# Modulation sums by transposes; mask and row maximum in one instruction; the forget gate's query term inside the score product

### What is the reference?

```python
# even: 8 heads in a window of 128 with a sink and a slope per head, and 8 heads with a forget gate
logits = logits - slopes * dist                       # window heads
logits = where(valid, logits, -inf)
p = softmax(concatenate([logits, sink]))[..., :-1]

logits = einsum(q_i, k) * scale + c_i[..., :, None] - cum[:, :, None, :]   # forget-gate heads
logits = where(pos[None, :] <= t[:, None], logits, -inf)                   # (without c in odd)
p = softmax(logits)

# odd: 8 heads as the last without the gate ("mla"), 8 over the selected keys with slopes ("dsa")

# second block, 2 layers x 9 rows of 1024
mod = c_act @ ada_w[layer] + ada_b[layer]
```

### Which lines change?

In the loops of the dense feed-forward layers the sum of a turn over the partitions is made by eight transposes of `ADC` into two banks of PSUM and one reduction by VectorE over 1024 columns, in place of eight products with a column of ones. In attention one `tensor_tensor_reduce` for each block of queries writes the negated masked logits and their minimum; it stands in place of the mask's one or two passes, the maximum and, in window heads, the minimum with the sink. The exponential takes a scale of -1 and waits for each block by itself. The slope's inverse moves into the scale of Q, the selection mask takes in the causal one, and the forget gate's query term becomes eight rows in Q (made by GpSimd) against rows of ones in K, in place of the tile `CTOK`.

```diff
+            if plan[0].kind == "even":
+                pool.wait_ge(S("fold"), N_FOLD)
+                pool.wait_ge(S("ct"), 1)
+                gmul(QF[HD + 32:HD + 40, :, :], bc(ID[0:8, 0:8].unsqueeze(2), (8, 8, T)),
+                     bc(CT[0:8, :].unsqueeze(1), (8, 8, T)), ALU.mult).then_inc(S("fox_rows"), 1)
...
                     if u >= 2:
-                        pe.wait_ge(S("logits"), u - 1)
+                        pe.wait_ge(S("logits"), 2 * (u - 1))
+                    if w.kind == "fox" and w.h == 0:
+                        pe.wait_ge(S("fox_rows"), 2)
...
-                pe.wait_ge(S("ct"), 1)
                 pe.wait_ge(S("cols"), ROW_TILES)
-                for t in range(TT):
-                    ins = nc.tensor.transpose(PS[:, 4, 8 * t:8 * t + 8], CT[0:8, t * P:(t + 1) * P], ID[0:8, 0:8])
-                ins.then_inc(S("ct_ps"), 1)
-                pe.wait_ge(S("ctok"), 1)
...
-                        mod_sums(turn + j // 5, PS[:, 6, 0:AW // P])
+                        sums_by_token(turn + j // 5)
...
+            def sums_by_token(turn):
+
+                pe.wait_ge(S("mod_acc"), TURN * (turn + 1))
+                pe.wait_ge(S("mod_out"), turn)
+                for m in range(AW // P):
+                    ins = nc.tensor.transpose(PS[:, 6 + m // 4, m % 4 * P:(m % 4 + 1) * P], ADC[:, m * P:(m + 1) * P], ID)
                 ins.then_inc(S("mod_ps"), 1)
...
-                        f(w.q, q_, ACT.Copy, scale=w.scale).then_inc(S("qk"), 1)
+                        f(w.q, q_, ACT.Copy, scale=CON[:, C_QSC + i // 2:C_QSC + i // 2 + 1]).then_inc(S("qk"), 1)
...
-                        act.wait_ge(S("nm"), u + 1)
                         if u >= 2:
                             act.wait_ge(S("pt_ps"), u - 1)
                         if w.kind == "window":
+                            act.wait_ge(S("logits"), 2 * (u + 1))
                             c(f(ES[:, b, :], NM[:, b, :], ACT.Exp, bias=SINK[:, w.h:w.h + 1]))
                         for t, (c0, c1) in enumerate(BLK):
-                            f(PB[:, b, c0:c1], LG[:, b, c0:c1], ACT.Exp, bias=NM[:, b, t:t + 1],
+                            act.wait_ge(S("logits"), 2 * u + t + 1)
+                            f(PB[:, b, c0:c1], LG[:, b, c0:c1], ACT.Exp, scale=-1.0, bias=NM[:, b, t:t + 1],
                               accum_out=SM[:, b, t:t + 1]).then_inc(S("p"), 1)
...
                         if w.kind == "window":
-                            stt(lg, CON[:, C_NEGW:C_NEGW + MW], slope, s, ALU.mult, ALU.add).then_inc(S("logits"), 1)
+                            bias, scale, bound = CON[:, C_NEGW:C_NEGW + MW], -slope, NSINK[:, w.h:w.h + 1]
                         elif w.kind == "dsa":
-                            stt(lg, CON[:, C_NEGC:C_NEGC + MW], slope, s, ALU.mult, ALU.add).then_inc(S("logits"), 1)
-                            dve.wait_ge(S("logits"), u + 1)
-                            c(tt(lg, lg, SELM, ALU.add))
-                        elif w.kind == "mla":
-                            tt(lg, s, CON[:, C_CAUS:C_CAUS + MW], ALU.add).then_inc(S("logits"), 1)
+                            bias, scale, bound = SELM, -slope, 3.0e38
                         else:
-                            for t, (c0, c1) in enumerate(BLK):
-                                ins = stt(lg[:, c0:c1], s[:, c0:c1], CTOK[:, t, w.h:w.h + 1],
-                                          CON[:, C_CAUS + c0:C_CAUS + c1], ALU.add, ALU.add)
...
-                        dve.wait_ge(S("logits"), u + 1)
+                            bias, scale, bound = CON[:, C_CAUS:C_CAUS + MW], -1.0, 3.0e38
                         for t, (c0, c1) in enumerate(BLK):
-                            ins = V.tensor_reduce(NM[:, b, t:t + 1], lg[:, c0:c1], AX.X, ALU.max, negate=True)
-                            if t == 0 or w.kind == "window":
-                                c(ins)
-                        if w.kind == "window":
-                            ins = ts(NM[:, b, :], NM[:, b, :], NSINK[:, w.h:w.h + 1], None, ALU.min)
-                        ins.then_inc(S("nm"), 1)
+                            V.tensor_tensor_reduce(lg[:, c0:c1], s[:, c0:c1], bias[:, c0:c1], scale, bound,
+                                                   ALU.add, ALU.min, NM[:, b, t:t + 1]).then_inc(S("logits"), 1)
...
-                V.memset(KF[HD:P, :, :], 0.0)
+                V.memset(KF[HD:HD + 32, :, :], 0.0)
+                V.memset(KF[HD + 32:P, :, :], 1.0)
...
+                        c(tt(SELM, SELM, CON[:, C_NEGC:C_NEGC + MW], ALU.add))
...
-                        mod_out(turn + j // 5 - 1, PS[:, 6, 0:AW // P])
+                        done = turn + j // 5 - 1
+                        dve.wait_ge(S("mod_ps"), done + 1)
+                        c(V.tensor_reduce(M8[:, 0:AW // P], PS[:, 6:8, :].rearrange("p b (m n) -> p (b m) n", n=P),
+                                          AX.X, ALU.add))
+                        mod_out(done, M8[:, 0:AW // P])
```

More of the change, by code:

```diff
@@ L74 @@
 HYB_SPANS = [(1024, 1792), (1792, 2560), (4096, 4624), (2560, 3328), (3328, 4096), (0, 768), (768, 1024)]
-C_ID, C_NEGW, C_NEGC, C_CAUS, C_TRIT, C_BD, C_COS, C_SIN, C_TIE, NCONST = np.cumsum(
-    [0, 128, MW, MW, MW, MW, 128, 32, 32, 16]).tolist()
+C_ID, C_NEGW, C_NEGC, C_CAUS, C_TRIT, C_BD, C_COS, C_SIN, C_TIE, C_QSC, NCONST = np.cumsum(
+    [0, 128, MW, MW, MW, MW, 128, 32, 32, 16, 4]).tolist()
 C_TRI, C_IOTA, C_EID, C_RANK, C_SLOT, C_IOTA2, C_SLOT2, C_FOLD, NALL = np.cumsum(
@@ L151, in constants @@
     c[:, C_TIE:C_TIE + 16] = 16 - np.arange(16)
+    c[:, C_QSC:C_QSC + 4] = HD ** -0.5 * 2.0 ** (2 * np.arange(4)[None, :] + p[:, None] // HD + 1)
     c[:, C_TRI:C_TRI + P] = (p[:, None] < p[None, :]) + 0.5 * np.eye(P)
@@ L1130, in mod_sums @@
                     ins = mm(dst[:, m:m + 1], ADC[:, m * P:(m + 1) * P], ONES[:, 0:1], start=True, stop=True)
+                ins.then_inc(S("mod_ps"), 1)
+            def sums_by_token(turn):
[3 more added lines that the diff above has]
+                    ins = nc.tensor.transpose(PS[:, 6 + m // 4, m % 4 * P:(m % 4 + 1) * P], ADC[:, m * P:(m + 1) * P], ID)
                 ins.then_inc(S("mod_ps"), 1)
@@ L1796, in copies @@
                         act.wait_ge(S("scores"), r.ub + (7 if i == 8 else 8 if i == 10 else i - 2))
-                        f(w.q, q_, ACT.Copy, scale=w.scale).then_inc(S("qk"), 1)
+                        f(w.q, q_, ACT.Copy, scale=CON[:, C_QSC + (i - 8) // 2:C_QSC + (i - 8) // 2 + 1])\
+                            .then_inc(S("qk"), 1)
                         if i == 8:
@@ L1834, in even @@
                         softplus_exp(SPW[0:8, 2, :], SPW[0:8, 1, :])
+                act.wait_ge(S("con_load"), 32)
                 attention(r, units_of("even"))
@@ L2461, in attention @@
                         if w.kind == "window":
-                            stt(lg, CON[:, C_NEGW:C_NEGW + MW], slope, s, ALU.mult, ALU.add).then_inc(S("logits"), 1)
+                            bias, scale, bound = CON[:, C_NEGW:C_NEGW + MW], -slope, NSINK[:, w.h:w.h + 1]
                         elif w.kind == "dsa":
-                            stt(lg, CON[:, C_NEGC:C_NEGC + MW], slope, s, ALU.mult, ALU.add).then_inc(S("logits"), 1)
-                            dve.wait_ge(S("logits"), u + 1)
-                            c(tt(lg, lg, SELM, ALU.add))
-                        elif w.kind == "mla":
-                            tt(lg, s, CON[:, C_CAUS:C_CAUS + MW], ALU.add).then_inc(S("logits"), 1)
-                        else:
-                            for t, (c0, c1) in enumerate(BLK):
-                                ins = stt(lg[:, c0:c1], s[:, c0:c1], CTOK[:, t, w.h:w.h + 1],
-                                          CON[:, C_CAUS + c0:C_CAUS + c1], ALU.add, ALU.add)
-                                if t == 0:
-                                    c(ins)
-                            ins.then_inc(S("logits"), 1)
-                        dve.wait_ge(S("logits"), u + 1)
-                        for t, (c0, c1) in enumerate(BLK):
-                            ins = V.tensor_reduce(NM[:, b, t:t + 1], lg[:, c0:c1], AX.X, ALU.max, negate=True)
-                            if t == 0 or w.kind == "window":
-                                c(ins)
-                        if w.kind == "window":
-                            ins = ts(NM[:, b, :], NM[:, b, :], NSINK[:, w.h:w.h + 1], None, ALU.min)
-                        ins.then_inc(S("nm"), 1)
+                            bias, scale, bound = SELM, -slope, 3.0e38
+                        else:
+                            bias, scale, bound = CON[:, C_CAUS:C_CAUS + MW], -1.0, 3.0e38
+                        for t, (c0, c1) in enumerate(BLK):
+                            V.tensor_tensor_reduce(lg[:, c0:c1], s[:, c0:c1], bias[:, c0:c1], scale, bound,
+                                                   ALU.add, ALU.min, NM[:, b, t:t + 1]).then_inc(S("logits"), 1)
                     if beside:
@@ L2530, in even @@
```

(5 more changed lines are left out.)

### What did one profiled run look like?

One profiled execution on the slowest core, in us unless ns is written; L12 is line 12 of the kernel. 1 busy time (PEld: TensorE's weight loads), 2 busy tenths in 40 slices (PEclk: granted clock), 3 DMA queues, 4 the chain that ended last, 5 costly groups with the idle time before them and its releaser, 6 DMA issues.

```text
span 2397.6 us, 33751 instructions
## 1 busy us (share of the span) xinstructions
PE 2244.0 (94%) x13722; PEld 1983.7 (83%) x13722; DVE 1724.0 (72%) x2127; ACT 1178.2 (49%) x1392; POOL 230.3 (10%) x182
## 2 busy tenths in 40 slices
PE   7789999998679999997999989899999999988998
PEld 7668888888468888886999988699989988867997
DVE  4767679994767678997877786777677766576554
ACT  3553356883444346785334673343343345434333
POOL 5100312312000302320000001000000020000000
PEclk9889999998889999998999999999999999999999
DMA  9128779994116779995886323388668734305652
GB/s 250 53 94 301 255 264 331 359 357 161 53 39 263 256 249 329 356 368 186 308 268 227 143 71 124 140 283 280 228 227 292 271 125 157 124 1 189 207 176 71
DMA packets 241451, 505.56 MB, mean 211 GB/s; under 512 B 10383, under 2 KB 104529, under 8 KB 241296
## 3 DMA queue, kind: packets, MB, share of 16 engines
q1 hardware_dynamic: 216144, 417.84, 49.8%
q10 hardware_dynamic: 21600, 77.09, 9.0%
q0 software_dynamic: 3552, 8.47, 1.4%
HBM read 502.31 MB, written 1.05 MB: 210 GB/s over the span
## 4 chain that ended last, share of the span: by engine, by line
PE 60%; DVE 11%; ACT 2%; issue 1%; DMA 0%; ACTq 0%; DVEq 0%
PE PS L1072 21%; PE PS L1088 10%; PE PS L915 7%; PE PS L1164 5%; PE PS L873 4%; PE PS L1263 2%; DVE WGL L2310 2%; PE PS L1283 2%; PE PS L1173 1%; PE PS L1327 1%; DVE AR L2313 1%; DVE AR L2310 1%; PE PS L1130 1%; PE PS L1359 1%; PE PS L1542 1%
## 5 line engine op out<-in xcount | busy, mean ns | idle before, releaser
L2310 DVE TENSOR_TENSOR WGL<-ring,WGH 128x2048 fp32r<-128x2048 f32 (+1 forms) x291 | 597.1, 2060 | 235.2 <-ACT WGH L1750 120.7
L1072 PE MATMUL PS<-XTB,WGH 128*128 128x256 f32 x2816 | 515.9, 285 | 5.6 <-DVE XTB L2310 5.2
L1072 PEld LDWEIGHTS PS<-XTB,WGH 128*128 128x128 f32 x2816 | 446.9, 193 | 16.4 <-issue 8.3
L1072 PE MATMUL PS<-XTB,WGL 128*128 128x256 f32 x1408 | 399.8, 284 | 0.0
L1072 PEld LDWEIGHTS PS<-XTB,WGL 128*128 128x128 f32 x1408 | 271.4, 193 | 0.0
L2310 DVE TENSOR_TENSOR WDL<-ring,WDH 128x1024 fp32r<-128x1024 f32 (+1 forms) x136 | 217.0, 1596 | 35.1 <-ACT WDH L1907 23.2
L1907 ACT ACTIVATE WGH<-ring 128x2048 fp32r<-128x2048 f32 x96 | 183.3, 1913 | 113.0 <-PE PS L1164 39.4
L1750 ACT ACTIVATE WGH<-ring 128x1024 fp32r<-128x1024 f32 (+2 forms) x107 | 145.1, 1360 | 179.8 <-PE PS L915 59.3
L915 PE MATMUL PS<-XTB,WGH 128*128 128x256 f32 x1088 | 206.4, 291 | 12.2 <-DVE WGL L2310 9.8
L1950 ACT ACTIVATE XN<-PS 128x256 f32<-128x256 f32 x88 | 33.7, 383 | 353.3 <-PE PS L1072 321.3
L915 PEld LDWEIGHTS PS<-XTB,WGH 128*128 128x128 f32 x1088 | 173.3, 195 | 23.3 <-DVE WGL L2310 11.6
(11 more groups left out here) (509 smaller groups left out, 4487.7 us busy)
## 6 DMA issues: line engine op xcount, KB each, us to landing
FA<-in_ada_w ACTq DMA_DIRECT2D x144, 512.0 KB, 6.2
ring<-in_moe_w_up SPq DMA_DIRECT2D x64, 1024.0 KB, 7.2
ring<-in_moe_w_gate SPq DMA_DIRECT2D x64, 1024.0 KB, 7.9
ring<-in_moe_w_down SPq DMA_DIRECT2D x64, 1024.0 KB, 7.7
ring<-in_ffn_w_gate SPq DMA_DIRECT2D x44, 1024.0 KB, 5.5
ring<-in_ffn_w_up SPq DMA_DIRECT2D x44, 1024.0 KB, 9.5
ring<-in_ffn_w_down SPq DMA_DIRECT2D x44, 1024.0 KB, 7.0
ring<-in_hyb_w_in SPq DMA_DIRECT2D x10, 1152.0 KB, 6.6
```

The lines of the kernel that those rows point to most:

```text
L1072: ins = mm(PS[:, 4 + b, m * T:(m + 1) * T], w_[:, b, w], x_[:, k, :], start=k == 0 and q == 0, stop=k == KD - 1 and q == 2)
L2310: return V.tensor_tensor(out_, x_, y_, op)
```

### What were the times without the change?

| what | value |
|---|---|
| time, median of 3 runs | 2402.66 us (2399.29 to 2403.03) |
| time of the profiled execution | 2399.36 us |
| its span | 2397.6 us |
| TensorE (PE) busy | 2244.0 us, 94% |
| VectorE (DVE) busy | 1724.0 us, 72% |
| ScalarE (ACT) busy | 1178.2 us, 49% |
| GpSimd (POOL) busy | 230.3 us, 10% |
| mean granted clock of TensorE | 0.965 of full speed |

### What did the forecast say?

TensorE was taken to bound the feed-forward layers, VectorE the first eight odd heads, ScalarE the other heads after the change. Savings of 7 + 3.6 + 4 + 4.8, about 19 us, gave 2384 us, range 2373 to 2396.

### Faster or slower?

Change in run time: -1.1%.

The changed kernel takes 2376.25 us (median of 4 runs, 2372.39 to 2379.24) beside 2402.85 us before (2399.29 to 2403.06). The ratio is 0.9892, 95% interval 0.9881 to 0.9904: 26 us faster, with 23 to 29 us inside the interval.

What follows compares the result with a forecast made beforehand.

Steps and rivals of the forecast that it cites:

- the two larger terms: Feed-forward modulation sums, 7 us saved, and odd attention, 3.6 us in its first eight heads plus 4 us in its last.
- the ring that I assumed for even attention: Even attention: mask, sink's minimum and second maximum's wait leave a ring spanning two heads; 0.3 us per head, 4.8 us.
- Attention in the odd layer: Odd heads: joined instruction shortens VectorE's mask and maxima; forecast 7.6 us in all.
- its first eight heads: First eight odd heads: VectorE full at 3.34 us each; joined pair 0.85 us, saving 0.45 us a head, 3.6 us.
- the other eight heads: Last eight odd heads: second mask pass also goes, ScalarE's work of about 2 us limits; 0.5 us a head, 4 us.
- The modulation sums: Dense feed-forward layers: nine sums fall from 1.68 to 0.88 us, saving 7 us; VectorE's added reductions count nothing.
- The start of even attention: Forget gate's transposes end where TensorE waits anyway; extra GpSimd row needed only eight heads later: nothing gained or lost.
- The other side: Joined instruction takes twice the maximum's time, nine sums each make TensorE wait 1.5 us: near 2411 us; slower 0.05.

### Why was the prediction right, and which of its sizes were off?

The forecast was 2384 us with a range of 2373 to 2396; 2376.25 was measured. The direction held, and so did the mechanisms of the two larger terms, odd attention and the sums; the ring that I assumed for even attention did not. The gain was larger than forecast (26 us for 19). Most of it comes from two places: odd attention, whose exponentials from first to last went from 46.0 to 35.9 us, and the nine sums, 8.3 us. In the traces odd attention gave 2.5 us and the sums 1.3 us more than forecast, and even attention 2.8 us less, so that the parts come near my sum is in part luck.

- **Attention in the odd layer.** By their own runs this and the sums are of about the same size (8.6 and 9.1 us). I forecast 7.6 us. In its first eight heads the step said: VectorE is full, and the joined instruction saves 0.45 us a head, 3.6 us, as it would cost what a three-operand pass costs (0.85 us for both blocks). It cost 0.56 us for both blocks in place of 1.25 for mask and maxima: 0.69 us a head. VectorE's period per head fell from 3.34 to 2.66 us, and the eight distances between exponentials together from 27.49 to 20.79 us, 6.7 us. Of these, 4.8 us are VectorE's seven periods; most of the rest is in the ninth head, whose exponential starts 0.39 us behind its mask in place of 1.95, as two mask passes are gone. The cause was right, and the 3.6 us forecast for it were little more than half of what was measured. For the other eight heads I forecast 4 us; their seven distances fell from 18.55 to 15.12 us, 3.4 us; most are now 2.0 us, ScalarE's own work, as forecast. Two (2.42 and 2.71 us) lie around a stretch of lower clock, and the kernel before has such a stretch there too; in the kernel with each reduction made twice, at full clock, the seven sum to 14.0 us. With the odd layer changed alone the kernel was 8.6 us faster (6 to 11), and its exponentials spanned 36.0 us for 46.0. Letting the exponential of the first block wait for the second changed nothing (2375.3 us), so it is VectorE's shorter work that counts, not the earlier start.
- **The modulation sums.** Forecast: 1.68 us becomes 0.88 nine times, 7 us, with nothing for VectorE's reductions. Measured: 1.71 becomes 0.79 us from first matmul to the next line's, 8.3 us; the new sums alone made the kernel 9.1 us faster (6 to 12). That VectorE's 1.22 us would be hidden held: with every reduction made twice the kernel took 2375.1 us, no more than with one, and the nine sums lay as far apart (719.98 us from first to ninth, for 719.89).
- **Even attention.** Forecast: 0.3 us for each of 16 heads, 4.8 us, from a ring in which mask, sink and maximum lie. That step was wrong in its reach. Of the twelve distances from the fourth exponential to the last, six were already set by a shorter ring of two engines, exponential, transposes on TensorE, ScalarE's copy, next exponential: 2.33 us (window) and 2.0 us (forget gate) before and after. A seventh, with ScalarE's copies in it, hardly moved (3.03 to 2.93). The mask was last in three forget-gate heads behind ScalarE's copies of Q and K (3.07 to 2.6 us), in the last head (2.68 to 2.0) and in one window head (2.81 to 2.33). From fourth to last exponential the stage gained 2.7 us. The first three distances lost 0.75 us, in a stretch of lower clock (0.61 of full speed for 0.74). An extra pass of 0.56 us by VectorE in every even head cost nothing in the time (2375.4 us) and 0.3 us in the trace, in one window head.
- **The start of even attention.** I counted nothing for the transposes of the forget gate that are gone, nor for the GpSimd row. The first exponential starts 0.36 us earlier (88.02 for 88.38), but with the old even attention it came at 87.03 and 87.46 us in other kernels' executions, so neither shows.
- **The other side.** I feared a joined instruction of twice the maximum's time and sums that delay the weight splits. Its 256 columns took 420 ns, as long as the maximum alone, and twice the reductions delayed nothing.

These parts add up to 20.4 us, and the two profiled executions differ by 20.2 us. Following the same matmuls of TensorE through both shows that this close agreement is chance. The table gives what each profiled execution gained on the kernel before, stage by stage, in us (the times in the first column are those of the kernel before):

| stage | whole change | sums alone | even attention alone (its old odd heads lost a wait) | odd attention alone |
|---|---|---|---|---|
| even attention, to 203.40 | 0.2 | -3.2 | 0.6 | -3.0 |
| first routed layer, to 625.50 | 0.6 | 0.5 | -1.8 | 0.1 |
| odd attention, to 753.18 | 12.1 | -3.7 | 1.9 | 10.3 |
| second routed layer, to 1116.85 | -1.7 | 0.1 | 0.2 | 0.1 |
| dense layers and the rest, to 2374.41 | 8.9 | 9.8 | -0.3 | -0.5 |

The first stage starts at 83.60 us, with the transposes of Q and K. Odd attention and the sums stand out wherever they were changed. Even attention does not: its stage is 3 us longer in the two executions that left it as it was, so by itself it varies by more than the 2.0 us gained between its exponentials, and in the whole change only 0.2 us arrives at the next layer, with the clock granted from 84 to 203 us at 0.87 for 0.90. With the exponential waiting for both blocks, the same even attention gained 3.2 us on the kernel before in that stage, at 0.91. How much of its gain lasts is open.

The medians differ by 26 us. Part of that gap has a place in the traces: the profiled execution of before (2399.36 us) lies at the lower end of that kernel's runs (2399.29 to 2403.06), that of after (2379.18) at the upper end of its own (2372.39 to 2379.24). The same 600 matmuls of the second routed layer took 114 us at full clock before and 117 us after, with two stretches at the lower clock in them; windows over the profile (us, busy time by engine, granted clock, DMA share, GB/s), before and after:

```profile
873.00:987.00 114.00, 112.33 (x601) 96.26 (x600) 98.15 (x71) 72.67 (x54) 23.71 (x11) 1.00 0.89 319
```

```profile
860.00:977.00 117.00, 115.26 (x600) 98.50 (x599) 98.10 (x71) 72.68 (x54) 23.89 (x11) 0.97 0.87 313
```

The change touches nothing there, and in the kernel whose exponential waits for both blocks that layer ran at 1.00 again and the whole profiled execution took 2374.47 us. So an execution of the changed kernel can be some 3 us shorter by its clock in this layer alone. The three parts measured by themselves add up to 9.1 + 8.6 + 4.8 = 22.5 us, each with 3 us or so on either side. Of the 4.8 us some 2.3 belong to odd heads, so 20.2 us is the fairer sum; the 26 us (23 to 29) lie about as far above it as these intervals together allow. Whether the rest is the clock's alone was not settled.

### What carries over to other kernels?

Ask of each head or item which wait ends last, and count a saving only for those in which the shortened work is it: here the joined instruction was worth 0.69 us a head where VectorE was full, 0.47 us in forget-gate heads where the mask was last, and nothing where ScalarE waited for TensorE. The joined instruction cost what one reduction over its columns costs, not the sum of what it joins. Work moved from a full TensorE to a VectorE with idle time was free here; making it twice showed that there was room for more.

### What did the runs show of the hardware?

- Eight float32 products with one moving column each were sixteen passes of TensorE and took 1.71 us, 0.112 us from start to start; eight transposes with 128 moving columns were eight passes and took 0.87 us in the chain, 0.109 us from start to start. So the number of passes set the time of such small products, and not their moving columns; every pass had a weight load of its own. The Trainium skill ("TensorE: Matmul & The Clock Gate", "LDWEIGHTS (loading the stationary operand)") gives a weight load about its columns divided by 1.2, in ns; an estimate from that page is 107 ns for 128 columns, and the distances in the trace, 109 and 112 ns, are close to it. The group in the kernel before (busy us, mean ns of one; idle before):

```profile
L1130 PE MATMUL PS<-ONES,FA 128*128 128x1 f32 x16 | 1.8, 245 | 0.0
```

- A `tensor_tensor_reduce` with one operand in PSUM took 292 ns for 128 and 420 ns for 256 columns; with the sink's bound from SBUF beside it, 351 and 480 ns. Started back to back, its two blocks took 0.56 us together.
- Two reductions of VectorE with no wait between them took 0.61 us in place of 0.74 us with one, 0.13 us for the wait. In a stage that VectorE fills, that alone shortened a head from 3.34 to 3.21 us.
- The clock granted to TensorE falls from 2.4 to 1.2 GHz for single stretches at different places in executions of nearly the same program. Windows over the profile (us, busy time by engine, granted clock, DMA share, GB/s), before and after:

```profile
84.00:97.00 13.00, 9.49 (x50) 6.96 (x47) 7.04 (x24) 7.70 (x27) 0.00 (x0) 0.74 0.01 2
```

```profile
84.00:97.00 13.00, 10.33 (x45) 8.29 (x46) 3.96 (x22) 7.65 (x26) 0.00 (x0) 0.61 0.01 3
```

Over these first 13 us of even attention it was 0.74 of full speed before and 0.61 after, and the first three distances took 8.50 and 9.25 us.
